# Last down-projection step of a streaming encoder layer: old sums read into SBUF, added there, stored plainly in quarters

**Profiler page.** One profiled execution on the slowest core, in us unless ns is written; L12 is line 12 of the kernel. 1 busy time (PEld: TensorE's weight loads), 2 busy tenths in 40 slices (PEclk: granted clock), 3 DMA queues, 4 the chain that ended last, 5 costly groups with the idle time before them and its releaser, 6 DMA issues.

```text
span 2477.5 us, 49677 instructions
## 1 busy us (share of the span) xinstructions
PE 2419.4 (98%) x18962; PEld 2383.5 (96%) x18962; DVE 1771.5 (72%) x2509; ACT 1088.5 (44%) x1717; POOL 349.9 (14%) x413
## 2 busy tenths in 40 slices
PE   8999999999999999969999999999899999999998
PEld 8999999999999999969999999999899999999998
DVE  6466565656656564478888888888888888888885
ACT  5345353443534443354444444444544444444442
POOL 0000000000000100122222222222311111011110
PEclk9999999999999999989999999999999999999999
DMA  5433323332332523324443443444755555555553
GB/s 174 114 89 110 98 86 99 87 102 84 106 102 81 162 90 117 104 84 149 149 149 129 152 141 140 141 149 141 274 160 168 166 169 175 176 176 176 176 173 79
DMA packets 115401, 334.27 MB, mean 135 GB/s; under 512 B 12840, under 2 KB 20136, under 8 KB 115280
## 3 DMA queue, kind: packets, MB, share of 16 engines
q1 hardware_dynamic: 87920, 222.63, 27.3%
q0 software_dynamic: 26352, 106.60, 15.3%
q10 hardware_dynamic: 1008, 3.43, 0.4%
HBM read 273.51 MB, written 59.09 MB: 134 GB/s over the span
## 4 chain that ended last, share of the span: by engine, by line
PE 96%; DVE 2%; DMA 1%; issue 1%; ACT 0%; POOL 0%; SPq 0%; ACTq 0%; DVEq 0%
PE psum L575 36%; PE psum L787 18%; PE psum L789 18%; PE psum L791 18%; PE psum L602 1%; DVE forms_lo L1648 1%; PE psum L661 1%; PE psum L675 1%; PE psum L704 1%; PE psum L633 1%; PE psum L617 0%; PE psum L635 0%; PE psum L653 0%; DMA form_raw<-hidden_forms 0%; DVE wp_lo L1581 0%
## 5 line engine op out<-in xcount | busy, mean ns | idle before, releaser
L787 PE MATMUL psum<-forms_hi,wp_hi 128*128 128x272 f32 x3584 | 1040.8, 290 | 31.5 <-DVE forms_lo L1648 17.8
L789 PE MATMUL psum<-forms_lo,wp_hi 128*128 128x272 f32 x3584 | 1040.7, 290 | 0.0
L791 PE MATMUL psum<-forms_hi,wp_lo 128*128 128x272 f32 x3584 | 1039.5, 290 | 0.0
L787 PEld LDWEIGHTS psum<-forms_hi,wp_hi 128*128 128x128 f32 x3584 | 679.8, 190 | 33.8 <-issue 29.8
L791 PEld LDWEIGHTS psum<-forms_hi,wp_lo 128*128 128x128 f32 x3584 | 679.0, 189 | 0.0
L789 PEld LDWEIGHTS psum<-forms_lo,wp_hi 128*128 128x128 f32 x3584 | 678.7, 189 | 0.0
L1072 ACT ACTIVATE wp_hi<-ws 128x1024 fp32r<-128x1024 f32 x256 | 271.5, 1061 | 632.9 <-DVE ws L1598 294.7
L575 PE MATMUL psum<-act_hi,w_hi 128*128 128x272 f32 (+1 forms) x2336 | 491.0, 292 | 14.6 <-DVE act_lo L1251 9.6
L575 PE MATMUL psum<-act_lo,w_hi 128*128 128x272 f32 (+1 forms) x2336 | 484.5, 289 | 1.5 <-issue 1.5
L575 PE MATMUL psum<-act_hi,w_lo 128*128 128x272 f32 (+1 forms) x2336 | 484.0, 289 | 0.0
L575 PEld LDWEIGHTS psum<-act_hi,w_hi 128*128 128x128 f32 (+1 forms) x2336 | 366.2, 188 | 21.4 <-issue 16.0
(11 more groups left out here) (300 smaller groups left out, 2122.3 us busy)
## 6 DMA issues: line engine op xcount, KB each, us to landing
wa<-in_wpairs SPq DMA_DIRECT2D x252, 512.0 KB, 4.3
w_raw<-in_wstream SPq DMA_DIRECT2D x292, 256.0 KB, 2.7
hidden_forms<-hid POOLq DMA_DIRECT2D x32, 952.0 KB, 4.3
hid<-hidden_forms POOLq DMA_DIRECT2D x31, 952.0 KB, 8.3
out_yT<-cbuf POOLq DMA_DIRECT2D x64, 272.0 KB, 4.3
form_raw<-hidden_forms SPq DMA_DIRECT2D x7, 1088.0 KB, 9.8
res<-in_xT POOLq DMA_DIRECT2D x16, 272.0 KB, 5.0
kc_sb<-in_kcT POOLq DMA_DIRECT2D x8, 512.0 KB, 4.2
```

The lines of the kernel that those rows point to most:

```text
L787: nc.tensor.matmul(bank, wp_hi[:, w, s], form_hi(i)[:, k, :], start=i < 3 and k == 0, stop=False, skip_group_check=True)
L789: nc.tensor.matmul(bank, wp_hi[:, w, s], form_lo(i)[:, k, :], start=False, stop=False, skip_group_check=True)
L791: last = nc.tensor.matmul(bank, wp_lo[:, w, s], form_hi(i)[:, k, :], start=False, stop=k == HALF - 1, skip_group_check=True)
```

**Old kernel.**

- time, median of 3 runs: 2479.39 us (2476.77 to 2479.94)
- profiled execution: its own time: 2479.04 us
- profiled execution: span: 2477.5 us
- TensorE matmuls busy: 2419.4 us, 98% of the span
- VectorE busy: 1771.5 us, 72%
- ScalarE busy: 1088.5 us, 44%
- GpSimd busy: 349.9 us, 14%
- chain that ended last: TensorE 96%, VectorE 2%, DMA 1%, issue 1%

**Reference program.**

```python
# SEQ + DEC = 512 + 32 = 544 tokens, D_MODEL = 2048, D_FF = 8192, all f32
x  = x + jnp.concatenate([att, ml], axis=-1) @ p['w_out']
hn = rms_norm(x, p['norm2_w'])
x  = x + jnp.square(jax.nn.relu(hn @ p['w_up'])) @ p['w_down']   # the change acts on the last part of this
```

**Patch.** In the last down step (`t` = 31), GpSimd loads the two output tiles as they stand after three visits into `y_old`, a part of a `hid` buffer that is no longer used. VectorE takes the known terms from these old sums, adds the last products out of PSUM and writes the four quarters to `cbuf`. SyncE stores each quarter (136 KB) by a plain DMA as it gets ready, and waits for the four stores. GpSimd issues no accumulating DMA in this step. The other steps are as before.

```diff
+        y_old = hid[:, 1, 0:4, :]
...
@@ sync
+                for a, b, ready in ((1, 1, v_done), (0, 0, c11_done), (1, 0, c21_done), (0, 1, c12_done)):
+                    sp.wait_ge(ready, 2 * PAIRS)
+                    sp.dma_start(yT[:, KT - 2 + a, b * HB:(b + 1) * HB], cbuf[:, a, b, :]).then_inc(y_stored, 16)
+                sp.wait_ge(y_stored, 64)
@@ gpsimd
+                def load_sums():
+
+                    o = OUT_PAIRS - 1
+                    pool.wait_ge(refill_lo, 3 * (PAIRS - 2))
+                    pool.wait_ge(top_added, 16 * (PAIRS - OUT_PAIRS))
+                    pool.wait_ge(low_added, 16 * (PAIRS - OUT_PAIRS))
+                    pool.dma_start(y_old, yT[:, 2 * o:2 * o + 2, :].rearrange("p a (b t) -> p (a b) t", b=2)
+                                   ).then_inc(y_loaded, 16)
...
-                    for t in range(end, first_tile + OUT_PAIRS):
+                    for t in range(end, min(first_tile + OUT_PAIRS, PAIRS - 1)):
+                        if t == PAIRS - 2:
+                            load_sums()
                         down_out(Step(t), first_tile)
-                pool.wait_ge(top_added, 16 * PAIRS)
-                pool.wait_ge(low_added, 16 * PAIRS)
+                pool.wait_ge(top_added, 16 * (PAIRS - 1))
+                pool.wait_ge(low_added, 16 * (PAIRS - 1))
@@ vector
+                def last_down():
+
+                    t, p = Step(PAIRS - 1), Step(2 * PAIRS - 1)
+                    old_11, old_12, old_21, old_22 = (y_old[:, i, :] for i in range(4))
+                    wp_lo_part(p, 3)
+                    from_u(p)
+                    wp_lo_part(p, 4)
+                    sum_4(p)
+                    refill(t + (-1), 2)
+                    dve.wait_ge(y_loaded, 16)
+                    dve.wait_ge(u_done, 2 * PAIRS)
+                    nc.vector.tensor_tensor(old_12, old_12, x_first[:], ALU.subtract)
+                    nc.vector.tensor_tensor(old_21, old_21, y_first[:], ALU.subtract)
+                    nc.vector.tensor_tensor(old_22, old_22, y_first[:], ALU.subtract).then_inc(y_less, 1)
+                    dve.wait_ge(y_less, 1)
+                    dve.wait_ge(product_done, 14 * PAIRS - 4)
+                    nc.vector.tensor_tensor(old_22, old_22, bank_z, ALU.subtract).then_inc(c22_done, 1)
+                    dve.wait_ge(c22_done, 2 * PAIRS)
+                    dve.wait_ge(top_added, 16 * (PAIRS - 1))
+                    dve.wait_ge(product_done, 14 * PAIRS - 3)
+                    nc.vector.tensor_tensor(cbuf[:, 1, 1, :], bank_x, old_22, ALU.add).then_inc(v_done, 1)
+                    wp_lo_part(p, 6)
+                    dve.wait_ge(low_added, 16 * (PAIRS - 1))
+                    dve.wait_ge(product_done, 14 * PAIRS - 2)
+                    nc.vector.tensor_tensor(cbuf[:, 0, 0, :], bank_y, old_11, ALU.add).then_inc(c11_done, 1)
+                    dve.wait_ge(product_done, 14 * PAIRS - 1)
+                    nc.vector.tensor_tensor(cbuf[:, 1, 0, :], bank_x, old_21, ALU.add).then_inc(c21_done, 1)
+                    dve.wait_ge(product_done, 14 * PAIRS)
+                    nc.vector.tensor_tensor(cbuf[:, 0, 1, :], bank_z, old_12, ALU.add).then_inc(c12_done, 1)
+
                 def down(t):
...
+                    if end:
+                        last_down()
+                        return
```

More of the change, by code:

```diff
@@ L301, in build @@
             refill_hi, refill_lo, top_added, low_added = sem("refill_hi"), sem("refill_lo"), sem("top_added"), sem("low_added")
+            y_loaded, y_less, y_stored = sem("y_loaded"), sem("y_less"), sem("y_stored")
             def head_steps(eng, prologue, both):
@@ L1758, in down @@
                         refill(t + (-1), 2)
-                    if not end:
-                        sum_1(p + 1)
-                        refill(t, 0)
+                    sum_1(p + 1)
+                    refill(t, 0)
                     if first:
@@ L1771, in down @@
                     nc.vector.tensor_copy(cbuf[:, 0, 0, :], bank_y).then_inc(c11_done, 1)
-                    if not end:
-                        wp_lo_part(p + 1, 0)
-                        sum_2(p + 1)
+                    wp_lo_part(p + 1, 0)
+                    sum_2(p + 1)
                     c21(p)
[L1776 to L1779, removed]
+                    wp_lo_part(p + 1, 1)
+                    wp_lo_part(p + 1, 5)
+                    refill(t, 1)
                     c12(p)
-                    if not end:
-                        wp_lo_part(p + 1, 2)
-                        sum_3(p + 1)
+                    wp_lo_part(p + 1, 2)
+                    sum_3(p + 1)
                 down_steps(dve, down)
```

**Forecast.** TensorE was taken to bound the kernel up to a tail; there 4.6 us behind VectorE would become 2.4 to 2.9, the closing 5.5 staying fixed. Forecast: 2479.4 - 2.0 = 2477.4 us, range 2475.0 to 2479.6.

**Effect.** Run time stayed within half a per cent, down by 0.3%.

| | before | after |
|---|---|---|
| time, median of 8 runs each | 2477.86 us (2476.77 to 2479.94) | 2470.59 us (2468.14 to 2473.19) |
| ratio, with its 95% interval | | 0.997 (0.996 to 0.9979) |
| profiled execution: its own time | 2479.04 us | 2468.14 us |
| profiled execution: span | 2477.5 us | 2466.6 us |
| last VectorE operation ends | 2467.39 us | 2464.43 us |

The kernel is 7.3 us faster (0.3%). The tail itself gives 7.9 us.

A forecast was written before the change was run, and what follows sets the result against it.

The forecast's parts named there:

- the last 5.5 us: End of the kernel, behind the last accumulating DMA's landing at about 2472.0 us to span end 2477.5; taken as fixed.
- a tail of some 10 us: Behind TensorE's matmuls, from 2466.95 us on: VectorE's read, GpSimd's accumulating DMA, the closing; the change acts here.
- the closing 5.5 us would have to shrink too: End of the span: condition for a gain of over 0.2% (5 us), chance 0.06.
- The size of the store's part: Tail behind VectorE: 4.6 us with the accumulating DMA, 2.4 to 2.9 with SyncE's plain store; gain 1.7 to 2.2 us.
- The starting point: Base of the forecast: 2479.4 us for the kernel before, whose three runs spread over 3.2 us.
- The work added off the path: Last step: four VectorE operations of 0.44 us each fit into 1.97 us of idling; the 544 KB load stays hidden.
- The way to a slower end: Last step: the added load shares DMA engines with weight loads, holding TensorE 3 to 4 us; about 2481 us; slower 0.04.

**Why the prediction was wrong: the last 5.5 us were not fixed.**

The main cause of the outcome: GpSimd ends its program with a DRAIN of 5.1 to 5.2 us, and before the change this DRAIN stood at the very end of the kernel, since GpSimd waited for the last accumulating DMA. The change gave the last step's output to SyncE, and the DRAIN began at 2448.6 us, beneath TensorE's work. When GpSimd was made to wait for the plain stores too, the changed kernel took 2475.99 us in place of 2470.42: 5.6 us of the 8.2 by which it is faster than the kernel before in the runs made beside it (2478.66 us). The other 2.7 us are the shorter way from VectorE's end to the landing of the last store.

- The place of the gain. The prediction said that TensorE bounds the kernel up to a tail of some 10 us and that the change acts on this tail alone. That held: the tail went from 10.1 to 2.2 us, and where TensorE's part ended moved only with the scatter of single executions (VectorE's last operation ended at 2467.39 us before and at 2464.43 and 2467.65 us in two executions of after).
- The step that failed: after the landing of the last store, "the 5.5 us that are left to the end of the span (2477.5) come after it, and I take them as fixed". They held the DRAIN of one engine, 5175 ns from 2472.0 us on. A closing that waits for all engines is as long as the latest of them makes it, and the change takes out of the last step just the engine with the long DRAIN: 0.4 us are left behind the landing. In its chances the prediction named this condition for a gain of over 5 us, "the closing 5.5 us would have to shrink too", and gave it 0.06 without asking which engine's instruction filled those 5.5 us.
- The size of the store's part. Forecast were 4.6 us from VectorE's end to the landing before and 2.4 to 2.9 after, a gain of 1.7 to 2.2. Measured were 4.4 us before (0.28 and a landing of 4.1) and 1.75 after, as a store of 136 KB landed in 1.7 us and not in the 2.3 to 2.6 that the sum allowed it, with 2.6 read from stores of 272 KB: 2.7 us, more than forecast.
- The starting point. The forecast of 2477.4 us was taken from a median of three runs, 2479.4 us; eight runs gave 2477.86. So 1.5 of the 6.8 us between forecast and result are the base, and the gain was forecast as 2.0 and came out as 7.3 us.
- The Trainium skill, "DMA: Bandwidth & Descriptors", section "Anatomy of one DMA — SWDGE (gpsimd) path", gives a DMA from GpSimd about 2.0 us of fixed time plus its bytes at 436 GB/s. For 136 KB that is an estimate of 2.3 us; the one plain store of this size from GpSimd took 2.0 us here, and a plain store of 272 KB from GpSimd, 2.6 us by the same estimate, took 2.3, so the traces roughly agree; the accumulating DMA of 272 KB took 4.1 to 4.2.
- The work added off the path. The prediction said that four VectorE operations (1.8 us) just fit into an idle stretch of 1.97 us. They did fit: from the first start to the last end it was 1.6 us, and 0.47 stayed idle. The step as a whole has three more operations and not four, since one now finishes the quarter behind that product where two did. The load of the old sums was issued at 2432.12 us, in the step before the last, took 5.3 us and was there 15 us before its first use.
- The way to a slower end, the load in conflict with the last step's weight loads, did not come: the load of the sums was issued 0.7 us behind the last weight load, which landed in 3.6 us, as it did before, and TensorE waited for none.

That the accumulation had to be given up for a store from SyncE is a point of the Trainium skill, "DMA: Bandwidth & Descriptors", section "SWDGE vs HWDGE vs iDMA", where accumulating DMAs are tied to GpSimd; every accumulating DMA of this kernel is GpSimd's, and no run here tries another issuer. With the accumulation kept and only the closing waits moved from GpSimd to SyncE, the kernel took 2477.32 us against 2478.66 (ratio 0.9984 to 1.0002, so no gain is clear of noise): the DRAIN then began with the last issue but lasted 8.26 us. So moving the waits alone is not enough; the accumulating DMA has to leave the end too. What lengthens the DRAIN there is open. With only the last quarter stored plainly by GpSimd, which waited for it, the kernel took 2476.3 us: a DMA that GpSimd issues and waits for at the end puts the DRAIN there, without any accumulation.

**What to carry to other kernels.**

Before a stretch behind the last landing is called fixed, look at the instructions that count as not busy in it: the one that ends last there names an engine, and the stretch shrinks if that engine is let go earlier. GpSimd's DRAIN took 5.1 to 8.3 us here, so let its last issue and its last wait lie further than that ahead of the end (in the changed kernel they lay some 18 us ahead or more), and leave the last stores and the waits for them to SyncE. Output that was gathered by accumulating DMAs can be finished on VectorE for its last visit, if a load of the sums so far can be hidden and VectorE has the time for one or two operations per piece.

**What the runs showed of the hardware that was not expected.**

- GpSimd's closing DRAIN takes 5093 ns in the changed kernel, where it begins right behind the landing of GpSimd's own last accumulating DMA, and also when it begins 22 us after that DMA's issue. It takes 5175 ns in the kernel before and behind a plain store that GpSimd waited for; what makes this difference of 0.08 us is not known. It takes 8260 ns when it starts together with the issue of an accumulating DMA. TensorE's takes 2227 to 2228 ns, ScalarE's 1089 to 1092, VectorE's 480, SyncE's 7.
- A plain store of 136 KB lands in 1.7 us from SyncE and in 2.0 us from GpSimd, a plain one of 272 KB from GpSimd in 2.3 us. An accumulating DMA of 272 KB lands in 4.0 to 4.4 us in the last two steps of the six traces, and in 6.2 us in the step ahead of them, where it is issued beside the weight loads (the kernels before and after).
- Adding one wait to GpSimd, which had no work left, at the end of its program cost 5.6 us of the kernel's time.
